# One core, two transformer blocks in fp32: shift and scale of the first block loaded in column quarters, half of w_in accumulated over k inside that load

## The diff under test

Shift and scale are loaded by quarters of their columns: a unit holds 512 columns of 512 rows, eight units make a quarter of both, and VectorE adds such a unit as four operations of 512 columns. Once a quarter is done, four of the 16 k tiles of x can be modulated and split. Between the units of the next quarters the rows of w_in are loaded, one k tile at a time with 1,744 of the 3,920 columns, and TensorE accumulates 14 tiles over k in seven PSUM banks. The other 17 tiles follow in four chunks of four and one single tile, with the 16 slabs of gate_m between them. All 16 slabs of shift_f are loaded in the mixers' stage, where there were 12. The row norm's statistics come earlier on ScalarE, and the angles of the rotary tables later on VectorE.

```diff
 U_ADA = 0
-U_WIN = U_ADA + 2 * KT
-_U_MLA = U_WIN + 16 + 12 * 3
+U_WIN = 48
+_U_MLA = U_WIN + 2 * 16 + 1
 U_UQ, U_UK, U_UV = [_U_MLA + n for n in (0, 1, 3, 5)], _U_MLA + 7, _U_MLA + 9
-U_ADAC = [_U_MLA + n for n in (2, 4, 6, 8, *range(10, 18))]
+U_ADAC = [_U_MLA + n for n in (2, 4, 6, 8, *range(10, 22))]
...
+def w_in_unit(k):
+    return 8 + 3 * k if k < 12 else 32 + k
+def mod_unit(q, m):
+    return m if q == 0 else 8 + 3 * (4 * (q - 1) + m // 2) + 1 + m % 2
...
+    def ada_columns(u, acc, q, j):
+        dve.wait_ge(landed[u % RING], landed_at(u, 0, 0))
+        at_least(dve, raw_done, 2 * u)
+        cols = slice(q * CW, (q + 1) * CW)
+        for n in range(4):
+            op = dve.scalar_tensor_tensor(acc[:, cols], raw[:, u % RING, n * CW:(n + 1) * CW], csil[:, 4 * j + n:4 * j + n + 1],
+                                          acc[:, cols], ALU.mult, ALU.add)
+            if n < 3:
+                dve_link(op)
+            else:
+                op.then_inc(raw_done, 2)
+    def w_in_row(k):
+        u, w = w_in_unit(k), W_WIN + 2 * k
+        def tile(s, bank, half, t, m=P):
+            o, wt = pb[0:m, bank, half * SEQ:(half + 1) * SEQ], slice(t, t + m)
+            mm(o, whi[:, s, wt], xh[:, k, 0:SEQ], start=(k == 0 and half == 0), stop=False, skip_group_check=True)
+            mm(o, whi[:, s, wt], xl[:, k, 0:SEQ], start=False, stop=False, skip_group_check=True)
+            return mm(o, wlo[:, s, wt], xh[:, k, 0:SEQ], start=False, stop=(k == KT - 1), skip_group_check=True)
+        s0, s1 = w % SLOTS, (w + 1) % SLOTS
+        pe.wait_ge(raw_done, 2 * u + 1)
+        for n in range(6):
+            tile(s0, n // 2, n % 2, n * P)
+        if k:
+            tile(s0, 3, 1, 6 * P, ROPE + GRANK).then_inc(used, 1)
+        pe.wait_ge(raw_done, 2 * u + 2)
+        tile(s1, 3, 0, 0)
+        if k == 0:
+            tile(s0, 3, 1, 6 * P, ROPE + GRANK)
+        for n in range(6):
+            last = tile(s1, 4 + n // 2, n % 2, (n + 1) * P)
+        last.then_inc(used, 1 if k else 2)
...
+    def w_in_chunk(u, w, b0, behind=None):
+        for h in range(8):
+            s = (w + h) % SLOTS
+            pe.wait_ge(raw_done, 2 * (u + 2 * (h // 2)) + h % 2 + 1)
+            for kk in range(2):
+                k = 2 * h + kk
+                for f in range(4):
+                    o = pb[:, b0 + f // 2, (f % 2) * SEQ:(f % 2 + 1) * SEQ]
+                    t = slice(kk * CW + f * P, kk * CW + (f + 1) * P)
+                    mm(o, whi[:, s, t], xh[:, k, 0:SEQ], start=(k == 0 and f % 2 == 0), stop=False, skip_group_check=True)
+                    mm(o, whi[:, s, t], xl[:, k, 0:SEQ], start=False, stop=False, skip_group_check=True)
+                    last = mm(o, wlo[:, s, t], xh[:, k, 0:SEQ], start=False, stop=(k == KT - 1), skip_group_check=True)
...
-        shift_f(9, 11)
+        shift_f(9, 12)
         for h in (0, 1):
             states(h + 2)
             normed(h)
-        shift_f(11, len(U_ADAC))
+        shift_f(12, len(U_ADAC))
...
-        def w_in_pair(u, col_a, ca_width, col_b, i, nu, k0, ag=False):
-            at, ada_at = (in_turn, [in_turn(2 * m + 1) + 1 for m in range(4)]) if ag else (with_ada, ADA_AT)
-            for c, (col0, width) in enumerate(((col_a, CW), (col_b, ca_width))):
-                for j in range(4):
-                    n = 4 * c + j
-                    un = u + at(n)
-                    src = w_in[4 * j * P:(4 * j + 4) * P, bass.ds(col0, width)].rearrange("(a p) n -> p a n", a=4)
-                    dst = raw[:, un % RING, :].rearrange("p (a n) -> p a n", a=4)
-                    load(un, src, dst[:, :, 0:width], i, nu)
-                    if c == 1 and ag:
-                        src = w_in[4 * j * P:(4 * j + 4) * P, C_AG:C_AG + P].rearrange("(a p) n -> p a n", a=4)
-                        sp.dma_start(dst[:, :, width:CW], src).then_inc(landed[un % RING], 16)
-                    if n % 2:
-                        ada_load(u + ada_at[n // 2], 2, k0 + (n // 2) * P, i, nu)
-                    elif ag:
-                        ada_load(un + 1, 3, n // 2 * P)
-        for j in range(RING):
-            ada_load(U_ADA + j, 0, j * P)
-        with sp.Fori(0, KT // RING - 1) as i:
-            for j in range(RING):
-                ada_load(U_ADA + RING + j, 0, i * (RING * P) + (RING + j) * P, i, RING)
-        with sp.Fori(0, KT // RING) as i:
-            for j in range(RING):
-                ada_load(U_ADA + KT + j, 1, i * (RING * P) + j * P, i, RING)
-        w_in_pair(U_WIN, 0, 3 * P, QRANK, 0, 0, 0, ag=True)
-        with sp.Fori(0, 3) as i:
-            c0 = C_QG + 2 * CW * i + (C_RG - C_AG) * (i // 2)
-            w_in_pair(U_WIN + 16, c0, CW, c0 + CW, i, 12, i * (4 * P) + 4 * P)
+        def mod_load(q, m):
+            sixth, j = (1, m) if m < 4 else (0, m - 4)
+            u = mod_unit(q, m)
+            src = w_ada[4 * j * P:4 * (j + 1) * P, sixth * D + q * CW:sixth * D + (q + 1) * CW]
+            load(u, src.rearrange("(a p) n -> p a n", a=4), raw[:, u % RING, :].rearrange("p (a n) -> p a n", a=4))
+        def row_load(k):
+            u, rows = w_in_unit(k), w_in[k * P:(k + 1) * P, :]
+            load(u, rows[:, 0:C_QG], raw[:, u % RING, 0:C_QG])
+            sp.dma_start(raw[:, u % RING, C_QG:C_QG + GRANK], rows[:, C_AG:C_RG]).then_inc(landed[u % RING], 16)
+            sp.dma_start(raw[:, u % RING, 7 * P:14 * P], rows[:, C_QG:C_QG + 7 * P]).then_inc(landed[u % RING], 16)
+        for m in range(8):
+            mod_load(0, m)
+        for k in range(KT):
+            row_load(k)
+            if k < 12:
+                mod_load(k // 4 + 1, 2 * (k % 4))
+                mod_load(k // 4 + 1, 2 * (k % 4) + 1)
+        for c, parts in enumerate(WIN_PARTS):
+            for j in range(4):
+                u, at = U_WIN + 2 * (4 * c + j), 0
+                to = raw[:, u % RING, :].rearrange("p (a n) -> p a n", a=4)
+                for col0, width in parts:
+                    src = w_in[4 * j * P:4 * (j + 1) * P, col0:col0 + width].rearrange("(a p) n -> p a n", a=4)
+                    if at:
+                        sp.dma_start(to[:, :, at:at + width], src).then_inc(landed[u % RING], 16)
+                    else:
+                        load(u, src, to[:, :, 0:width])
+                    at += width
+                ada_load(u + 1, 2, (4 * c + j) * P)
+        load(U_WIN + 32, w_in[:, IN1 - P:IN1].rearrange("(a p) n -> p a n", a=KT),
+             raw[:, (U_WIN + 32) % RING, :].rearrange("p (a n) -> p a n", a=KT))
...
-                ada_load(u, 3, (4 + src) * P)
+                ada_load(u, 3, src * P)
...
-        pe.wait_ge(raw_done, 2 * KT)
-        ada_cols(adaA, 0)
-        pe.wait_ge(raw_done, 4 * KT)
-        for j in range(4):
-            for k in range(4 * j, 4 * j + 4):
-                last = mm(pb[:, 1 + j, k - 4 * j:k - 4 * j + 1], adaB[:, k * P:(k + 1) * P], ones[:, 0:1], start=True, stop=True)
-            last.then_inc(sem("scale_sum"), 1)
-        chunk(U_WIN, W_WIN, 0, 0, SEQ, in_turn, 0, x_split=0)
-        chunk(U_WIN, W_WIN + 8, 4, 0, SEQ, in_turn, 4)
-        with pe.Fori(0, 2) as i:
-            pe.wait_ge(bank_free, FREE0 + 1 + 2 * i)
-            chunk(U_WIN + 16, W_WIN + 16, 0, 0, SEQ, with_ada, 0, i=i, nu=12)
-            pe.wait_ge(bank_free, FREE0 + 2 + 2 * i)
-            chunk(U_WIN + 16, W_WIN + 24, 4, 0, SEQ, with_ada, 4, i=i, nu=12)
-        pe.wait_ge(bank_free, FREE0 + 5)
-        chunk(U_WIN + 40, W_WIN + 48, 0, 0, SEQ, with_ada, 0, behind=(3, pe_latents))
+        for q in range(4):
+            pe.wait_ge(raw_done, 2 * mod_unit(q, 7) + 2)
+            at_least(pe, sem("mod_out"), q)
+            for n, acc in ((0, adaA), (1, adaB)):
+                for k in range(4 * q, 4 * q + 4):
+                    last = mm(pb[:, 7, KT * n + k:KT * n + k + 1], acc[:, k * P:(k + 1) * P], ones[:, 0:1], start=True, stop=True)
+            last.then_inc(sem("mod_sum"), 1)
+            pe.wait_ge(sem("x_split"), q + 1)
+            for k in range(4 * q, 4 * q + 4):
+                w_in_row(k)
+        for c, (bank, ready) in enumerate(((0, 1), (2, 4), (0, 6), (2, 7))):
+            pe.wait_ge(sem("z_out"), ready)
+            w_in_chunk(U_WIN + 8 * c, W_WINB + 8 * c, bank, (3, pe_latents) if c == 0 else None)
...
+        def row_hi(k):
+            u, w = w_in_unit(k), W_WIN + 2 * k
+            split_hi(u, w, 0, n=C_QG + GRANK, off=0)
+            split_hi(u, w + 1, 0, n=7 * P, off=7 * P)
         for k in range(KT):
+            row_hi(k)
             if k % 4 == 0:
-                act.wait_ge(sem("scale_out"), k // 4 + 1)
-            act.activation(xf[:, k, 0:SEQ], xf[:, k, 0:SEQ], ACT.Identity, scale=mods[:, 1, k:k + 1],
-                           bias=mods[:, 0, k:k + 1]).then_inc(sem("modulated0"), 1)
+                q = k // 4
+                act.wait_ge(sem("mod_out"), q + 1)
+                for kk in range(4 * q, 4 * q + 4):
```

(223 more changed lines are left out.)

7 lines of the change are left out of this document (1 added, 6 removed).

## The program it belongs to

```python
ada = silu(c) @ w_ada + b_ada                    # (2048,) @ (2048, 12288)
shift_m, scale_m, gate_m, shift_f, scale_f, gate_f = split(ada, 6)
h = rms_norm(x, g_pre_mix) * (1 + scale_m) + shift_m
z = h @ w_in                                     # (256, 2048) @ (2048, 3920)
c_q, c_kv, k_rope, q_g, k_g, v_g, a_g, r_g = split_cols(z)   # 512 256 64 512 512 1024 16 1024
o = concat([mla_mixer(c_q, c_kv, k_rope, ...), gla_mixer(q_g, k_g, v_g, a_g, r_g, ...)]) @ w_out
x = x + gate_m * rms_norm(o, g_post_mix)
h = rms_norm(x, g_pre_ffn) * (1 + scale_f) + shift_f
x = x + gate_f * rms_norm((silu(h @ w_ffn_gate) * (h @ w_ffn_up)) @ w_ffn_down, g_post_ffn)
# then a second block of another kind, with its own weights
```

## The kernel as it stood

| what | value |
|---|---|
| time, median of 3 runs (lowest, highest) | 2619.01 us (2618.89, 2619.17) |
| span of the profiled execution | 2619.3 us |
| TensorE busy, whole span | 2408.6 us, 92% |
| VectorE busy, whole span | 1568.9 us, 60% |
| ScalarE busy, whole span | 1074.5 us, 41% |
| TensorE busy from 0 to 120 us | 19.4 us (3.00 + 4.86 + 6.96 + 4.54) |
| TensorE busy from 300 to 500 us | 170.2 us (84.14 + 86.07) |
| read from memory | 502.40 MB, 193 GB/s over the span |

### One profiled run, no edit

How to read it: one execution, slowest core, us unless ns; L and a number is a source line. 1 busy time by engine, 2 the same in 40 slices (tenths; PEclk the granted TensorE clock), 3 DMA queues, 4 the chain that set the end, 5 groups by cost and what they waited for, 6 DMA issues and landing times.

```text
span 2619.3 us, 42998 instructions
## 1 busy us (share of the span) xinstructions
PE 2408.6 (92%) x16680; PEld 2236.7 (85%) x16680; DVE 1568.9 (60%) x1628; ACT 1074.5 (41%) x1235; POOL 125.8 (5%) x255
## 2 busy tenths in 40 slices
PE   1399986989999999999989999997999999999997
PEld 1399975889999889997789997597999988899975
DVE  6876678865555457754464895345555554555545
ACT  1144444354444334443443443335444433334433
POOL 1000000100000100001210000000000001000011
PEclk8599996989999999999989998589999999999998
DMA  8797643945555567765445452034355555555552
GB/s 355 299 349 278 216 173 140 386 163 192 180 188 185 193 213 276 275 238 174 165 147 176 166 172 80 1 133 157 129 183 185 176 180 193 182 183 179 186 180 96
DMA packets 177753, 505.63 MB, mean 193 GB/s; under 512 B 8217, under 2 KB 17190, under 8 KB 151030
## 3 DMA queue, kind: packets, MB, share of 16 engines
q1 hardware_dynamic: 175504, 498.10, 54.3%
q0 software_dynamic: 880, 3.51, 0.5%
q10 hardware_dynamic: 1288, 2.92, 0.3%
HBM read 502.40 MB, written 2.10 MB: 193 GB/s over the span
## 4 chain that ended last, share of the span: by engine, by line
PE 89%; DVE 6%; ACT 2%; issue 1%; DMA 1%; ACTq 0%; DVEq 0%; SPq 0%
PE pb L378 22%; PE pb L364 20%; PE pb L366 19%; PE pb L365 19%; DVE adaB L348 1%; PE pb L858 1%; PE pb L476 1%; PE pb L864 1%; DVE adaA L348 1%; DVE x L1359 1%; DMA raw<-w_ada 1%; ACT xf L435 0%; DVE xs L1352 0%; PE pb L860 0%; PE pb L681 0%
## 5 line engine op out<-in xcount | busy, mean ns | idle before, releaser
L342 DVE TENSOR_TENSOR wlo<-raw,whi 128x1024 fp32r<-128x1024 f32 x748 | 907.6, 1221 | 815.0 <-ACT whi L330 814.7
L330 ACT ACTIVATE whi<-raw 128x1024 fp32r<-128x1024 f32 x748 | 786.5, 1057 | 1227.3 <-PE pb L366 796.4
L364 PE MATMUL pb<-xh,whi 128*128 128x256 f32 (+2 forms) x4272 | 1212.4, 284 | 12.7 <-DVE accf L1422 3.2
L365 PE MATMUL pb<-xl,whi 128*128 128x256 f32 (+2 forms) x4272 | 1211.5, 284 | 0.0
L366 PE MATMUL pb<-xh,wlo 128*128 128x256 f32 (+2 forms) x4272 | 1210.6, 283 | 0.0
L364 PEld LDWEIGHTS pb<-xh,whi 128*128 128x128 f32 x4272 | 811.0, 190 | 15.1 <-issue 6.6
L365 PEld LDWEIGHTS pb<-xl,whi 128*128 128x128 f32 x4272 | 812.0, 190 | 0.0
L366 PEld LDWEIGHTS pb<-xh,wlo 128*128 128x128 f32 x4272 | 810.7, 190 | 0.0
L378 PE MATMUL pb<-whi,stg 128*128 128x512 f32 x1664 | 449.4, 391 | 11.8 <-DVE hb L1392 5.1
L378 PEld LDWEIGHTS pb<-whi,stg 128*128 128x128 f32 x1664 | 313.7, 189 | 79.0 <-DVE hb L1392 6.4
L378 PE MATMUL pb<-wlo,stg 128*128 128x512 f32 x832 | 257.9, 391 | 0.0
(11 more groups left out here) (369 smaller groups left out, 1304.4 us busy)
## 6 DMA issues: line engine op xcount, KB each, us to landing
raw<-w_ada SPq DMA_DIRECT2D x96, 1024.0 KB, 5.0
raw<-w_in SPq DMA_DIRECT2D x68, 1024.0 KB, 5.0
raw<-w_ffn_gate SPq DMA_DIRECT2D x44, 1024.0 KB, 5.0
raw<-w_ffn_up SPq DMA_DIRECT2D x44, 1024.0 KB, 5.1
raw<-w_ffn_down SPq DMA_DIRECT2D x44, 1024.0 KB, 4.8
raw<-w_gate SPq DMA_DIRECT2D x44, 1024.0 KB, 5.0
raw<-w_up SPq DMA_DIRECT2D x44, 1024.0 KB, 5.0
raw<-w_down SPq DMA_DIRECT2D x44, 1024.0 KB, 4.8
```

Of the source, the lines that this page charges most:

```text
L330: act.activation(to, src, ACT.Copy).then_inc(hi_ready, 1)
L342: dve.tensor_tensor(to, src, hi, ALU.subtract).then_inc(raw_done, 1)
L364: mm(o, whi[:, s, t], xh[:, k, c0:c1], start=(k == 0), stop=False)
L365: mm(o, whi[:, s, t], xl[:, k, c0:c1], start=False, stop=False)
```

## On the chip

Run time stayed within half a per cent, down by 0.37%.

The kernel takes 2608.11 us (median of five runs, 2606.88 to 2610.78) where it took 2619.01 before: a ratio of 0.9963 with a 95% interval of 0.9952 to 0.9974, so 10.9 us or 0.4% faster. The forecast was 2587.

What follows compares the result with a forecast made beforehand. The prediction took the loads to bound the load stage, with VectorE a little under and TensorE keeping up. From 2619 us it took 39 gained in the w_in stage and added 7 given back in the mixers: 2587, between 2572 and 2603.

Steps and rivals of the forecast that it cites:

- The bound of the load stage: Load of shift, scale and w_in rows: the loads set its length, 146 us, about 157 with x, constants and start.
- The pace of a row: In the load stage: a period of 8.7 us a row, of which TensorE needs about 5 us.
- The end of the rows: Row matmuls under the load: TensorE keeps up and ends the last four rows near 173 us.
- The chunk stage: After the rows: the other 816 matmuls take 98 us; with latents the w_in stage ends near 276 us.
- The mixers: Between w_in and w_out: four more slabs, 9.4 us of VectorE, give back a charged 7 us.
- The way to the other side: Load stage: granted clock stays at 0.50, rows in bursts, 10 us a row, kernel 2626 us; chance of slower 0.04.

## Review

### Why the prediction was right in sign and wrong in size

**The main cause.** TensorE now does 672 of its 1,488 w_in matmuls inside the load, and the ada sums behind w_in start 20.0 us earlier (294.8 for 314.8 us). That is the whole gain. It is small because VectorE paces the load stage. One row of w_in (128 of its 2048 rows, 1,744 columns) comes with two units of shift and scale, and takes VectorE 8.53 us, 6.47 of it additions. With one fourth of the additions left out the kernel took 2593.3 us for 2608.1, with three fourths left out 2589.1, and with half the bytes of those units left out instead, from the second quarter on, 2607.4, which is no change. And 7.2 us of the 20 are given back in the mixers.

**The bound of the load stage: missed.** The forecast let the loads pace the stage, 146 us at an estimated 319 GB/s for rows of 2 KB, and put VectorE's 94 us of additions and 35 of splits "a little under the load". The runs showed the reverse. The loads ran at 387 GB/s with the same packets once most additions were left out, and VectorE took from 11.5 to 155.1 us, 143.6 us, for all additions and the splits of 12 of the 16 rows, where the forecast's figures give it 120 (94 and 12/16 of 35). Four things are missing in these: an addition of 512 columns took 0.752 us and not 0.7, with 0.79 from one to the next, so that 32 units took 96.2 us busy and about 104 with the gaps; VectorE waited 4.5 us for the first units and spent 2.8 on the norm of x; and the first three handovers took some 8 us of its time, in which it formed scale and shift, split x and waited for TensorE and ScalarE in between.

The Trainium skill's page "VectorE: DVE Perf Modes", section "The TRN2 errata", says that VectorE pays a fixed cost per instruction, so that many small tiles pay it each time. The trace agrees: 2048 columns in four pieces took 3.01 us and in one piece 2.35.

The pace of a row came out near the forecast's by luck, 8.53 us and 8.7: a rate that was too low for the loads stood in for a VectorE that was slower than charged. (By the forecast's own rates a row with its units makes 9.1 us and not 8.7, its rows give 321 GB/s and not 319, and 128 additions of 0.7 make 90 us and not 94. None of this moves the sum much.)

**The end of the rows: 12 us off.** The forecast put it at 173 us, and it came at 185.1. About 8 of these us are the later end of the additions: 155.1 for the 147 that a load of 157 us implies, less 10 for the last four rows. The rest is the last handover, for which the forecast left about 6 us: it took 7.7 us from the last addition to the next matmul, and then four rows took 22.3 us and not 20, as after the wait of 5.7 us the granted clock is at 0.50, and matmuls follow each other at 0.21 us first and at 0.12 later. With three fourths of the additions and half the units' bytes both left out, the rows still ended only at 159.5 us: this handover (7.3 us each quarter) and TensorE itself had become the limit.

**The chunk stage: 7 us off.** The forecast had 103 us for the other 816 matmuls of w_in, which follow in chunks, and for the latents (the norm of c_q and c_kv and the rotation of k_rope); it took 110. TensorE waited 7.5 us for two splits. The granted clock was 1.00 behind the first wait, of 2.8 us, and 0.57 from 236 to 240 us, behind the second, of 4.7. VectorE was held by the rotary angles, which the change moved here (7.4 us from the first to the last operation), and by the latents (7.0 us). With most of the angles' arithmetic and one reciprocal left out the waits fell to 1.3 us, the stage to 102.1 and the kernel to 2596.8. VectorE's longest idle time in this stage, before the change (129 to 315 us) and after it (183 to 296 us): waited for, us in total, times, longest.

```profile
DVE wlo L342 <- ACT whi L330: 45.8, 37, 3.0
```

```profile
DVE wlo L349 <- ACT whi L337: 12.3, 9, 4.9
```

Before, the angles lay in the load, and VectorE had these 45.8 us to spare for the latents. That this room is what kept TensorE from waiting there is read from the traces; no run moved the angles back.

**The mixers: right.** The forecast charged 7 us for four more slabs of shift_f, because their additions lie on the path to w_out; measured are 7.2. The chain that ended last holds five whole additions there where it held one. With the last four slabs left out the mixers took 131.7 us, as before the change (132.1), and the kernel 2598.1 us. The 7 out of 9.4 us was a judgement, so its size is partly luck.

**The way to the other side did not come.** The forecast named a granted clock that stays at 0.50 in the load stage, for 2626 us. In the windows from 60 to 165 us it averaged 0.81 to 0.87. It was 0.50 behind each handover's wait of 5.7 us, and also inside two quarters behind a wait of 3.3 us for a split (113 to 117 and 149.5 to 151 us); behind the first such wait, at 74 us, it was 1.00. Each time it was back at 1.00 within some 6 us.

In sum, of the missing 21 us, 12 lie in the rows, 7 in the chunks, and the other 2 are within the scatter of the part behind w_out's start.

### What to carry to other kernels

When TensorE's work is moved under a load, first lay each engine's work per period side by side, with the gap from one instruction to the next in it, and with the work that comes once per piece, and not only the loads' bytes. Here the forecast's figures made 7.8 us a row for VectorE and 8.7 for the loads, and the runs 8.53 and, at 387 GB/s, 7.7: an estimate that is 10% off on either side turns the answer round. Narrower pieces let the next stage start sooner and charge the fixed cost of every instruction to the engine that makes them; here one fourth of the additions left out, which brings a unit's cost on VectorE down to about that of a whole slab, was worth 14.8 us, more than the change itself. And a handover through three engines costs a time per piece, so the number of pieces has a price of its own (7.3 us of TensorE's time each, in the run with additions and loads both cut).

### What the runs showed of the hardware

A busy share of 1.00 did not mean that the DMA queues were at their limit. From 100 to 120 us the share was 1.00 at 347 GB/s, and with three fourths of VectorE's additions left out it was 1.04 at 383 GB/s, with the same kinds of packets. The Trainium skill's page "Perfetto Trace Analysis", section "Identifying the Most-Contended Engine", calls occupancy misleading for the 16 DMA engines and takes HBM utilization in its place; the trace agrees that the share misleads. With only one fourth of the additions left out the loads came at 378 GB/s from 60 to 100 us, while VectorE was busy for 34.1 of the 40 us (35.9 with all additions, at 333 GB/s). And before the change, from 80 to 100 us, VectorE was adding for 18.7 of the 20 us and the slabs came at 406 GB/s. So a busy VectorE does not by itself hold the loads at 333. Whether its additions slow them by some smaller part, no run here separates.

Rows of 2 KB came some 6 to 11% slower than rows of 8 KB. From 15 to 30 us of the kernel after, where the loads are mostly units of 2 KB rows, it was 372 GB/s; the whole slabs of 8 KB rows before the change came at 397 to 418.

After TensorE had waited 5.7 us its granted clock was 0.50, at each of the four handovers. After 3.3 us it was 1.00 once and 0.50 twice, and after 2.8 us 1.00.

A VectorE addition of 512 columns took 752 ns and one of 2048 took 2350: by these two 1.04 ns a column and about 0.22 us that doesn't shrink. Interpolating from another form (256 columns in 425 ns) gave 0.70 and was 7% low.
